# The block inverse of a chunked RWKV-7 recurrence on 32x32 tiles of TensorE, in a new order

## The chip, the cores and the metric

The kernel runs on one core of a Trainium2 chip. The metric is the device time of one execution in microseconds (us). TensorE (PE) does the matrix products and transposes, its weight loads are shown as PEld; VectorE is DVE, ScalarE is ACT, GpSimd is POOL, and SyncE (SP) issues the DMAs. Everything is computed in float32; an ordinary f32 product of the program appears in the profile as two matmul records, a transpose as one, and the large layers use split high and low parts.

## The reference, cut to what matters

One layer: RMSNorm, one input projection, then two head groups side by side (RWKV-7 time mixing and a windowed attention), an output projection, a SwiGLU feed-forward, and a final RMSNorm. The change touches the time mixing, which is a recurrence over 1024 tokens for 8 heads with a 64x64 state, and the final norm:

```python
def step(S, inp):
    r_t, w_t, k_t, v_t, kk_t, a_t = inp
    sa = jnp.einsum('bhvk,bhk->bhv', S, -kk_t)
    S = (S * w_t[:, :, None, :]
         + sa[..., None] * (kk_t * a_t)[:, :, None, :]
         + v_t[..., None] * k_t[:, :, None, :])
    return S, jnp.einsum('bhvk,bhk->bhv', S, r_t)
...
x = x + (jax.nn.silu(gate) * up) @ w_down[l]
return rmsnorm(x, norm_final_g)
```

## The kernel before, in words

The tokens are taken in 8 tiles of 128. In a tile the term `sa` of each token depends on those of the tokens before it, so a unit triangular 128x128 matrix per head has to be inverted: `NB[:, h, 1, :]` holds its off-diagonal part. Only the inverses of the two 64x64 blocks on the diagonal are needed, since the second half of a tile is solved from the first by products with `NB` (lines 1493 to 1516). They are built in levels. The 16x16 diagonal blocks of all heads, 64 of them, are inverted on DVE with one block per partition (`lanes`, line 1613); then the level of 16 and the level of 32 join blocks with two products each on PE (`corners`, `updates`, lines 1410 and 1419).

The way to and from `lanes` goes through DRAM, because partitions change. `gather` (line 1326) writes `NB` to a scratch and reads the 16x16 blocks into `LA`. `scatter` (line 1340) writes the inverses and their transposes (`LM`) to `inv_scratch`, waits for that, and reads back the block diagonal matrices `X` (line 1351) and `XT` (line 1354). SP issues these in program order, then the next tile of values `vtk` (line 1370) and of decays `sgt` (line 1365), which queue behind them.

A level does, for all 8 heads as whole 128x128 products (helper `four`, line 1400, called for heads 0 to 3 and 4 to 7 with a PSUM bank each): T = NB' X on PE, masked to the corner blocks by DVE into `Ts` (line 1604), Y = Ts' XT on PE, added to `XT` by DVE (line 1611). Between the levels `X` is remade from `XT` by PE transposes (line 1407) and ACT copies (line 1547).

The order of the work of a tile is written out by hand in each engine's program, and each engine runs its own in order:

- PE (line 1452): level 16; transposes of the last tile's output (`outputs`, line 1433); transposes of `XT`; cumulative decays of tile t+2 (line 1254); level 32; R = alpha S + KB vtk (lines 1476, 1479); first part of O (line 1485); U low (1493); rho S into O (1497); R high (1501); kt vtk into the state (1511); U high (1514); products `k0`, `k1` (1518); state (1523); O (1527); `following` (line 1441): transposes to tokens, `k2`, `k3`, and `b0` to `b3` of tile t+2 (line 1271).
- DVE (line 1691): corners, `normalise`, updates, `outputs`, corners, updates, `prepare` of tile t+2 (line 1291), `lanes` of tile t+1, masks of `k` into `KB` (line 1321), the new state, mean and variance of O, and last the four masks of `b` into `NB`.
- ACT (line 1558): the copies of `X`, the exponentials of tile t+2 (line 1277), the copies of R and U halves (1570, 1572, 1547), the scaled state (1584), squares of O.

The waits are on counters per PSUM bank: a job claims its bank when the job before it there was read (`claim`), and the table `order5` (line 1221) gives each job its bank. R needs `s_S` (the scaled state) and `s_vtk`; `corners` needs X; `updates` needs XT; `lanes` needs LA.

At the very end of the kernel the output is brought from features to tokens by PE transposes (`by_tokens`, line 2349), ACT squares and sums each 128x512 block (`square`, line 2428), and two row-groups of tiles get their root, inverse and scale (lines 2434, 2525, 2530, 2537).

## Time and profile before

| | us |
|---|---|
| three runs | 1330.05, 1324.71, 1329.82 (median 1329.82) |
| the profiled execution | 1324.93 |
| span of its instructions | 1323.0 |
| the recurrence, about | 340 to 574 in the span |
| mean granted TensorE clock | 0.994 of full speed |

The span runs from the first to the last instruction; 1.9 us of the execution lie around it. Start times in the profile count from the span's start. A row of the timeline joins consecutive instructions of one kind: its start, the time from the first one's start to the last one's end, and in brackets the idle time of the engine before it with what ended it.

### The profile page before, as it was taken

Reading aid. Unit: us, or ns where it says so; the run is one execution under the profiler, and the core shown is the slowest. Engines: PE = TensorE matmul, PEld = TensorE weight load, DVE = VectorE, ACT = ScalarE, POOL = GpSimd, SP = SyncE. Lnnn points to the kernel's source line nnn. Section 1 sums busy time; section 2 is a strip of 40 time slices with the busy share of each in tenths; the row PEclk is TensorE's granted clock in tenths of the full one; section 3 lists DMA queues with packets and bytes.
Section 4 is the critical chain, followed back from the end, with each engine's and each line's share of the span. In section 5 each row is a group of like instructions: output and inputs, shape, how many; then the busy total and the mean of one; then the engine's idle time right before and its main releaser. Section 6 shows DMA issues by size and latency. Waiting matters only on the chain.

```text
span 1323.0 us, 18110 instructions
## 1 busy us (share of the span) xinstructions
PE 1275.8 (96%) x6973; PEld 1057.7 (80%) x6973; DVE 853.1 (64%) x1308; ACT 479.3 (36%) x847; POOL 254.3 (19%) x196
## 2 busy tenths in 40 slices
PE   7999999989899999999999999999999999999996
PEld 6888888655698888888878888888888888888885
DVE  6865623399778787744476656566777676546765
ACT  6100032488422232234363333333333334333334
POOL 0476600034300000000003331332233200000001
PEclk9999999999999999989999999999999999999998
DMA  5576532200322333333214123214544567766643
GB/s 222 173 246 232 207 121 92 104 2 17 80 71 71 75 103 94 115 123 127 80 48 127 52 93 96 83 62 159 175 141 162 191 222 293 250 210 209 210 140 135
DMA packets 117232, 179.05 MB, mean 135 GB/s; under 512 B 30368, under 2 KB 59040, under 8 KB 116896
## 3 DMA queue, kind: packets, MB, share of 16 engines
q1 hardware_dynamic: 117152, 177.96, 41.0%
q8 instruction: 53, 0.87, 0.3%
q14 instruction: 27, 0.22, 0.0%
HBM read 123.90 MB, written 53.49 MB: 134 GB/s over the span
## 4 chain that ended last, share of the span: by engine, by line
PE 88%; DVE 7%; issue 2%; DMA 2%; ACT 2%; POOL 0%; DVEq 0%; SPq 0%; ACTq 0%; POOLq 0%
PE bank L2317 28%; PE bank L369 21%; PE bank L2417 15%; PE bank L1400 4%; PE bank L474 2%; PE bank L383 2%; PE bank L1271 1%; PE bank L1527 1%; PE bank L1485 1%; PE bank L1479 1%; DVE scores L1178 1%; PE bank L992 1%; PE bank L1497 1%; PE bank L1514 1%; PE bank L1501 1%
## 5 line engine op out<-in xcount | busy, mean ns | idle before, releaser
L2317 PE MATMUL bank<-thi,ahi 128*128 128x512 f32 x320 | 124.5, 389 | 0.0
L2317 PE MATMUL bank<-tlo,ahi 128*128 128x512 f32 x320 | 124.5, 389 | 0.0
L2317 PE MATMUL bank<-thi,alo 128*128 128x512 f32 x320 | 124.5, 389 | 0.0
L2417 PE MATMUL bank<-ch,dwh 128*128 128x512 f32 x308 | 120.3, 391 | 0.6 <-DVE dwl L1995 0.6
L2417 PE MATMUL bank<-ch,dwl 128*128 128x512 f32 x308 | 119.9, 389 | 0.0
L2417 PE MATMUL bank<-cl,dwh 128*128 128x512 f32 x308 | 119.8, 389 | 0.0
L348 DVE TENSOR_TENSOR ring_wlo<-ring_raw,ring_whi 128x1024 fp32r<-128x1024 f32 x30 | 40.6, 1352 | 121.9 <-ACT ring_whi L342 121.9
L369 PE MATMUL bank<-hhi,ring_whi 128*128 128x512 f32 x288 | 114.4, 397 | 0.0
L369 PE MATMUL bank<-hhi,ring_wlo 128*128 128x512 f32 x288 | 112.2, 390 | 0.0
L369 PE MATMUL bank<-hlo,ring_whi 128*128 128x512 f32 x288 | 112.1, 389 | 0.0
L2317 PE MATMUL bank<-x1hi,ahi 128*128 128x512 f32 x240 | 93.4, 389 | 0.0
L2317 PE MATMUL bank<-x1lo,ahi 128*128 128x512 f32 x240 | 93.4, 389 | 0.0
L2317 PE MATMUL bank<-x1hi,alo 128*128 128x512 f32 x240 | 93.4, 389 | 0.0
L342 ACT ACTIVATE ring_whi<-ring_raw 128x1024 fp32r<-128x1024 f32 x30 | 31.6, 1057 | 153.8 <-PE bank L369 142.2
L1991 ACT ACTIVATE dwh<-dwr 128x1408 fp32r<-128x1408 f32 x28 | 38.7, 1382 | 112.7 <-PE bank L2417 108.1
L2317 PEld LDWEIGHTS bank<-thi,alo 128*128 128x128 f32 x320 | 60.1, 188 | 12.6
L2317 PEld LDWEIGHTS bank<-thi,ahi 128*128 128x128 f32 x320 | 60.1, 188 | 12.5
L2317 PEld LDWEIGHTS bank<-tlo,ahi 128*128 128x128 f32 x320 | 60.1, 188 | 12.4
L2417 PEld LDWEIGHTS bank<-ch,dwh 128*128 128x128 f32 x308 | 57.8, 188 | 12.9 <-DVE dwl L1995 1.0
L2417 PEld LDWEIGHTS bank<-ch,dwl 128*128 128x128 f32 x308 | 57.8, 188 | 12.1
L2417 PEld LDWEIGHTS bank<-cl,dwh 128*128 128x128 f32 x308 | 57.8, 188 | 11.8
L369 PEld LDWEIGHTS bank<-hhi,ring_whi 128*128 128x128 f32 x288 | 54.1, 188 | 11.9 <-issue 1.0
(336 smaller groups left out, 2862.2 us busy)
## 6 DMA issues: line engine op xcount, KB each, us to landing
hraw<-hid_scratch SPq DMA_DIRECT2D x12, 1024.0 KB, 5.7
hid_scratch<-hid SPq DMA_DIRECT2D x22, 512.0 KB, 6.1
hid_scratch<-rt SPq DMA_DIRECT2D x11, 1024.0 KB, 4.7
dwr<-down_sums SPq DMA_DIRECT2D x16, 704.0 KB, 4.2
ring_raw<-in_w_in SPq DMA_DIRECT2D x20, 512.0 KB, 4.3
raw_a<-in_w_gate_up SPq DMA_DIRECT2D x20, 512.0 KB, 4.4
raw_b<-in_w_gate_up SPq DMA_DIRECT2D x20, 512.0 KB, 5.2
dwr<-in_w_down SPq DMA_DIRECT2D x12, 704.0 KB, 4.1
```

The costliest lines, as they stand in the source:

```text
L342: act.activation(self.ring.hi[:, s, 0:self.kt, :], self.ring.raw[:, s, 0:self.kt, :], ACT.Copy).then_inc(self.ring.hi_ready, 1)
L348: dve.tensor_tensor(self.ring.lo[:, s, 0:self.kt, :], self.ring.raw[:, s, 0:self.kt, :], self.ring.hi[:, s, 0:self.kt, :].bitcast(F32), AL ...
L369: mm = pe.matmul(o[:, :], wpart[:, s, k, :], apart[:, k, c], start=i == 0, stop=i == n - 1)
L383: mm = pe.matmul(bank[self.J.bank_of[f"{s}{half}"]][:, :], wpart[:, s, ks[n], :], apart[:, ks[n], c], start=n == 0 and i == 0, stop=n == l ...
L474: mm = pe.matmul(b[:, :], wpart[:, s, k, :], apart[:, k, c], start=k == 0 and i == 0, stop=k == KD - 1 and i == 2)
L992: mm = pe.matmul(bank[6][HD * e:HD * e + HD, p * P:(p + 1) * P], vt[:, t + j, (p // 2) * HD:(p // 2 + 1) * HD], pt[:, p % 2, j, e, :], sta ...
L1178: ins = dve.tensor_tensor_reduce(sc[:, h, c0:BAND], b[:, i * BAND + c0:(i + 1) * BAND], bias[:, h, c0:BAND], HD ** -0.5, snk[:, h:h + 1], ...
L1271: mm = pe.matmul(b[e][:, i * 2 * P:(i + 1) * 2 * P].rearrange("p (a n) -> p a n", a=2), src[r, 2 * g + i, tok(t)], rho_alpha(t, r, 2 * g + ...
L1400: mm = pe.matmul(b[:, j * P:(j + 1) * P], lhs(4 * g + j), rhs(4 * g + j), start=j == 0, stop=j == 3, skip_group_check=True)
L1991: act.activation(dw_hi[m % 2][:, :, :], dw_raw[m % 2][:, :, :], ACT.Copy).then_inc(ring2.hi_ready, 1)
L2317: mm = pe.matmul(b[:, :], w[:, k, :], m[:, k, :], start=opens and k == 0 and i == 0, stop=not (j, n) in parts and k == 3 and i == 2, skip_ ...
L2417: mm = pe.matmul(b[:, :], w[m % 2][:, k, :], a[:, k, :], start=opens and k == 0 and i == 0, stop=name not in PART2 and k == KF - 1 and i = ...
```

## The change

The inverse is kept as two 64x64 blocks per head (`X` and `XT` have 64 columns, in place of 128), and its products are made on 32x32 tiles of the array, for each head four or two products that sit on different row and column groups (`blocks_of`). Level 16 also updates `X` by products of its own (job `x1`), which replace the eight transposes and the two ACT copies. Level 32 needs no mask, and its result is copied rather than added. ACT takes the copy `t2` of level 32. The masks of level 16 become one operation with a factor per partition. The reads of `X` and `XT` become two DMAs each, of 64 partitions with 64 columns per head. On PE, R moves between the first corner products and the first updates (for tile 0 ahead of both), the first part of O, with the outputs of the last tile, between the updates and the second corners, the cumulative decays behind those, and rho S ahead of U low. On DVE the masks of `b` move from the end of a tile's work to behind the next tile's first corner. At the end of the kernel three of the four 128-column parts of the last blocks are transposed two steps earlier and squared while PE works on, so that 128 columns are left to square after the last product. Left out below: the constants, the new sizes of tiles and semaphore counts, two places where the slice of `XT` follows its new width, and renamed jobs in waits.

```diff
@@ -1220,11 +1214,9 @@
         order5 = plan_cum(1) + plan_k(0) + plan_next(0) + plan_b(1)
         for t in range(NT):
-            order5 += [("t10", t, 0), ("t11", t, 6), ("y10", t, 4), ("y11", t, 5)]
+            order5 += [("t1", t, 1), ("R", t, 0), ("y1", t, 4), ("x1", t, 6), ("O", t, 5)]
             order5 += [("ot", t - 1, 7)] if t else []
-            order5 += [("x10", t, 2), ("x11", t, 3)] + plan_cum(t + 2)
-            order5 += [("t20", t, 0), ("t21", t, 6), ("y20", t, 4), ("y21", t, 5)]
-            order5 += [("R", t, 0), ("O", t, 5), ("U", t, 2)]
+            order5 += [("t2", t, 2)] + plan_cum(t + 2) + [("y2", t, 4), ("U", t, 2)]
             order5 += ([("S", t, 3)] if t < NT - 1 else []) + plan_k(t + 1) + plan_next(t + 1) + plan_b(t + 2)
         C = Plan(order5 + [("ot", NT - 1, 7)])
@@ -1340,18 +1332,21 @@
             def scatter(t):
                 sp.wait_ge(s_inv16, t + 1)
                 if t:
-                    sp.wait_ge(s_xt, 16 * t)
+                    sp.wait_ge(s_xt, 32 * t)
                 sp.dma_start(bass.AP(d_i.tensor, 0, [[IMG2, 64], [P, 2 * BLK], [1, BLK]]),
                              LM.rearrange("p (r j) -> p r j", j=BLK)).then_inc(s_img2, 16)
                 if t:
-                    C.result(sp, "t21", t - 1)
+                    C.result(sp, "t2", t - 1)
                 else:
                     A.result(sp, "rn", NT - 1)
                 sp.wait_ge(s_img2, 16 * t + 16)
-                sp.dma_start(X[:, :, :], bass.AP(d_i.tensor, P, [[2 * P, P], [8 * IMG2, H], [1, P]])).then_inc(s_xl, 16)
-                if t:
-                    C.result(sp, "U", t - 1)
-                sp.dma_start(XT[:, :, :], bass.AP(d_i.tensor, 0, [[2 * P, P], [8 * IMG2, H], [1, P]])).then_inc(s_xt, 16)
+                for m, o, done in ((X, P, s_xl), (XT, 0, s_xt)):
+                    if t and m is XT:
+                        C.result(sp, "U", t - 1)
+                    for q in range(2):
+                        sp.dma_start(m[q * HD:(q + 1) * HD, :, :],
+                                     bass.AP(d_i.tensor, o + q * (2 * P + 1) * HD, [[2 * P, HD], [8 * IMG2, H], [1, HD]])
+                                     ).then_inc(done, 16)
             A.result(sp, f"sc{NP - 1}", NT - 1)
             sp.dma_start(sgt[:, :], sg_dram[tok(1), :]).then_inc(s_sgt, 16)
@@ -1401,27 +1396,50 @@
                                    skip_group_check=True)
                 return mm
...
+            def blocks_of(b, count, lhs, rhs, groups):
+                n = len(groups) * H
+                for h in range(H):
+                    for g in groups:
+                        lo, ro = lhs(g, h), rhs(g, h)
+                        to = g[2]
+                        mm = pe.matmul(b[32 * to:32 * to + 32, h * count:(h + 1) * count] if len(ro.shape) == 2 else
+                                       b[32 * to:32 * to + 32, h * count:(h + 1) * count].rearrange("p (a w) -> p a w", a=2),
+                                       lo, ro, start=h == 0, stop=h == H - 1, skip_group_check=True)
+                return mm
+            def rows(g):
+                return slice(32 * g, 32 * g + 32)
+            FOUR = [(g, g % 2, g) for g in range(4)]
             def corners(n, t):
...
+                if n == 1:
+                    b = C.claim(pe, "t1", t)
+                    pe.wait_ge(s_xl, 32 * t + 32)
+                    C.done(blocks_of(b, 16, lambda g, h: NB[t % 2][rows(g[0]), h, 1, rows(g[0])],
+                                     lambda g, h: X[rows(g[0]), h, 32 * g[1]:32 * g[1] + 16], FOUR), "t1", t)
+                else:
+                    b = C.claim(pe, "t2", t)
+                    C.emptied(pe, "x1", t)
+                    C.done(blocks_of(b, 32, lambda g, h: NB[t % 2][rows(g[0]), h, 1, rows(g[2])],
+                                     lambda g, h: X[rows(g[0]), h, 0:32], [(0, 0, 1), (2, 0, 3)]), "t2", t)
             def updates(n, t):
...
+                C.emptied(pe, f"t{n}", t)
+                if n == 1:
+                    b = C.claim(pe, "y1", t)
+                    C.done(blocks_of(b, 32, lambda g, h: Ts1[rows(g[0]), h, :],
+                                     lambda g, h: XT[rows(g[0]), h, :].rearrange("p (a w) -> p a w", a=2)[:, :, 16:32], FOUR),
+                           "y1", t)
+                    b = C.claim(pe, "x1", t)
+                    C.done(blocks_of(b, 16, lambda g, h: XT[rows(g[0]), h, 0:32],
+                                     lambda g, h: Ts1[rows(g[0]), h, 0:16], [(0, 0, 0), (2, 0, 2)]), "x1", t)
+                else:
+                    C.emptied(pe, "y1", t)
+                    b = C.claim(pe, "y2", t)
+                    C.done(blocks_of(b, 32, lambda g, h: Ts2[rows(g[0]), h, :],
+                                     lambda g, h: XT[rows(g[0]), h, 32:64], [(1, 0, 0), (3, 0, 2)]), "y2", t)
             def tokens(t):
@@ -1453,20 +1471,8 @@
                 more = t + 1 < NT
                 for g in range(4):
                     C.emptied(pe, f"b{g}", t)
-                corners(1, t)
-                pe.wait_ge(s_xt, 16 * t + 16)
-                updates(1, t)
                 if t:
...
+                    corners(1, t)
                     pe.wait_ge(s_S, t)
                 pe.wait_ge(s_vtk, 16 * t + 16)
                 for g in range(4):
...
                                    start=False, stop=False, skip_group_check=True)
                 mm.then_inc(s_r, 1)
+                if not t:
+                    corners(1, t)
+                pe.wait_ge(s_xt, 32 * t + 32)
+                updates(1, t)
                 bo = C.claim(pe, "O", t)
                 for h in range(H):
                     pe.matmul(bo[:, h * HD:(h + 1) * HD], KB[:, h, 0, :], vtk[:, h * HD:(h + 1) * HD], start=h == 0,
                               stop=False, skip_group_check=True)
...
+                if t:
+                    outputs(t - 1)
+                corners(2, t)
+                if t + 2 < NT:
+                    cumulative(pe, t + 2)
+                updates(2, t)
                 for p in range(NP):
                     pe.matmul(bo[:, p * P:(p + 1) * P], rho(t, p), S[:, p, :], start=False, stop=False,
                               skip_group_check=True)
+                bu = C.claim(pe, "U", t)
+                C.emptied(pe, "y2", t)
+                pe.wait_ge(s_rlow, t + 1)
+                for h in range(H):
+                    mm = pe.matmul(bu[low, h * HD:(h + 1) * HD], XT[low, h, :], rs_[low, h * HD:(h + 1) * HD],
+                                   start=h == 0, stop=h == H - 1, skip_group_check=True)
+                mm.then_inc(s_u, 1)
                 pe.wait_ge(s_ulow, t + 1)
                 for h in range(H):
                     mm = pe.matmul(br[high, h * HD:(h + 1) * HD], NB[t % 2][low, h, 1, high],
...
                 if last:
                     mix_high(act, 0)
-                keep_x("x1", t)
-                if last:
+                    C.result(act, "x1", t)
                     mix_high(act, 1)
-                if t + 2 < NT:
-                    exponentials(act, t + 2, 0, 1)
-                if last:
                     mix_high(act, 2)
                 act.wait_ge(s_r, t + 1)
                 act.activation(rs_[low, :], bank[0][low, :], ACT.Copy).then_inc(s_rlow, 1)
+                keep("t2", t, row(Ts2[:, :, :]), cols=32 * H)
+                if t + 2 < NT:
+                    exponentials(act, t + 2, 0, 1)
                 act.wait_ge(s_u, t + 1)
                 act.activation(us_[low, :], bank[2][low, :], ACT.Copy).then_inc(s_ulow, 1)
...
-                    b = C.result(dve, f"y{n}{g}", t).rearrange("p (h n) -> p h n", h=4)
-                    v = halves(XT[:, 4 * g:4 * g + 4, :], n, 1)
-                    C.read(dve.tensor_tensor(v, halves(b, n, 1), v, ALU.add), f"y{n}{g}", t)
+            def first_corners(t):
+                b = C.result(dve, "t1", t)[:, 0:16 * H].rearrange("p (h n) -> p h n", h=H)
+                C.read(dve.tensor_scalar(Ts1[:, :, 0:16], b, cst[:, C_PAIR + 2:C_PAIR + 3], None, ALU.mult), "t1", t)
+            def first_updates(t):
+                b = C.result(dve, "y1", t)[:, 0:32 * H].rearrange("p (h a n) -> p h a n", h=H, a=2)
+                v = XT.rearrange("p h (a n) -> p h a n", a=2)[:, :, :, 16:32]
+                c = C.result(dve, "x1", t)[:, 0:16 * H].rearrange("p (h n) -> p h n", h=H)
+                C.read(dve.tensor_tensor(X[:, :, 0:16], c, X[:, :, 0:16], ALU.add), "x1", t)
+                C.read(dve.tensor_tensor(v, b, v, ALU.add), "y1", t)
+            def last_updates(t):
+                b = C.result(dve, "y2", t)[:, 0:32 * H].rearrange("p (h n) -> p h n", h=H)
+                dve.tensor_copy(XT[0:32, :, 32:64], b[0:32, :, :])
+                C.read(dve.tensor_copy(XT[64:96, :, 32:64], b[64:96, :, :]), "y2", t)
             def lanes(t):
@@ -1687,21 +1694,20 @@
             A.emptied(dve, "g", NT - 1)
             dve.wait_ge(s_gm, NT)
             dve.wait_ge(s_z5, 8)
-            masked(dve, "b", NB[1], 1, 0, 1, 2, 3)
             for t in range(NT):
                 last = t == NT - 1
-                corners(1, t)
+                first_corners(t)
+                if t + 1 < NT:
+                    masked(dve, "b", NB[(t + 1) % 2], t + 1, 0, 1, 2, 3)
                 if t:
                     normalise(t - 1)
-                updates(1, t)
+                first_updates(t)
                 if t:
                     outputs(t - 1)
                 if last:
                     mix_low(dve, 0)
-                corners(2, t)
-                if last:
                     mix_low(dve, 1)
-                updates(2, t)
+                last_updates(t)
                 if not last:
                     if t + 2 < NT:
                         prepare(dve, t + 2)
@@ -1734,8 +1740,6 @@
                     masked(dve, "k", KB, t + 1, 2, 3)
                 dve.wait_ge(s_osq, t + 1)
                 dve.tensor_reduce(var, osq[:, :, :], AX_X, ALU.add).then_inc(s_var, 1)
-                if t + 2 < NT:
-                    masked(dve, "b", NB[t % 2], t + 2, 0, 1, 2, 3)
             OUT.split_lo(dve, 1, 0)
             normalise(NT - 1)
             outputs(NT - 1)
...
@@ -2351,10 +2355,14 @@
             pe.wait_ge(s_added, {(1, 1): 4, (1, 0): 8, (0, 0): 12, (0, 1): 12 + end}[half, g])
             for n in range(4):
                 b = D2.bank(f"f{half}{g}", n) if first else D2.claim(pe, f"f{half}{g}", n)
+                if first:
+                    pe.wait_ge(s_sq8, 12 + n + 1)
                 for q in range(first, end):
                     mm = pe.transpose(b[:, q * P:(q + 1) * P], blocks[half, g][q][:, n * P:(n + 1) * P], ident)
                 if end == 4:
                     D2.done(mm, f"f{half}{g}", n)
+                else:
+                    mm.then_inc(s_part, 1)
         def stage8_sync(sp):
             def residual(i):
@@ -2411,7 +2419,7 @@
                 for k in range(KF):
                     if q == 0 and k % 4 == 0:
                         pe.wait_ge(s_cl, 3 * j + k // 4 + 1)
-                    if m == 4 * len(TURN) - 1 and k == KF - 2:
+                    if m == 4 * len(TURN) - 1 and k == 7:
                         by_tokens(pe, 0, 1, 0, 3)
                     for i, (w, a) in enumerate(((dw_hi, hi), (dw_hi, lo), (dw_lo, hi))):
                         mm = pe.matmul(b[:, :], w[m % 2][:, k, :], a[:, k, :], start=opens and k == 0 and i == 0,
                 act.activation(fin[:, t, g * HALF:(g + 1) * HALF], b[:, :], ACT.Square, accum_out=st[:, g, t:t + 1]
+                               ).then_inc(s_sq8, 1)
+            def square_three(n):
+                act.wait_ge(s_part, len(parts) + 12 + n + 1)
+                act.activation(fin[:, n, HALF:HALF + 3 * P], D2.bank("f01", n)[:, 0:3 * P], ACT.Square,
+                               accum_out=st[:, 4, n:n + 1]).then_inc(s_sq8, 1)
+            def square_last(n):
+                b = D2.result(act, "f01", n)
+                act.activation(fin[:, n, HALF + 3 * P:D], b[:, 3 * P:HALF], ACT.Square, accum_out=st[:, 1, n:n + 1]
                                ).then_inc(s_sq8, 1)
...
...
                     root(0)
                 if m == 27:
                     first_columns(0)
+                    for n in range(4):
+                        square_three(n)
             for n in range(3):
-                square(0, 1, n)
+                square_last(n)
             root(1)
-            square(0, 1, 3)
+            square_last(3)
             first_columns(1)
@@ -2555,6 +2575,8 @@
                     dve.wait_ge(s_res[1], 16 * 7 + 16)
                     order(dve.tensor_tensor(a, a, res[1][:, :], ALU.add))
                 combine(m)
+            dve.wait_ge(s_sq8, 16)
+            order(dve.tensor_tensor(st[:, 0, 0:4], st[:, 0, 0:4], st[:, 4, 0:4], ALU.add))
             total(1)
             inverse(1)
             last_columns(0)
```

## Rows read from the trace of the kernel before

**Rows 1.** The page: busy us, share of the span, instructions, of each engine.

```profile
PE 1275.8 (96%) x6973; PEld 1057.7 (80%) x6973; DVE 853.1 (64%) x1308; ACT 479.3 (36%) x847; POOL 254.3 (19%) x196
```

**Rows 2.** Stretches: us, busy us of the engines with instructions, PE clock, DMA share, GB/s.

```profile
340.00:569.00 229.00, 215.84 (x1984) 198.33 (x1983) 171.97 (x372) 63.61 (x165) 17.69 (x20) 1.00 0.34 89
569.90:576.70 6.80, 6.25 (x23) 5.67 (x24) 4.07 (x6) 4.08 (x5) 0.00 (x0) 0.50 0.26 72
```

**Rows 3.** Waits of SP, then of PE, in the recurrence: total us, times, longest us.

```profile
SPq L1344 <- DVE LM L1664: 108.2, 8, 14.8
...
PE bank L1400 <- DMA X<-inv_scratch: 3.2, 7, 1.3
```

**Rows 4.** Timeline of SP around the loads of tiles 4 and 5.

```profile
462.73 0.38 SPq L1351 DMA_DIRECT2D X<-inv_scratch  x1
...
463.78 1.34 SPq L1370 DMA_DIRECT2D vtk<-v_scratch  x1
...
487.80 0.58 SPq L1344 DMA_DIRECT2D inv_scratch<-LM  x1
491.09 0.38 SPq L1351 DMA_DIRECT2D X<-inv_scratch  x1
```

**Rows 5.** DMA issues of the recurrence: count, KB each, median us from issue to landing.

```profile
X<-inv_scratch SPq DMA_DIRECT2D x8, 512.0 KB, 4.1
XT<-inv_scratch SPq DMA_DIRECT2D x8, 512.0 KB, 5.5
...
n_scratch<-NB SPq DMA_DIRECT2D x7, 512.0 KB, 3.2
...
vtk<-v_scratch SPq DMA_DIRECT2D x7, 256.0 KB, 5.5
...
LA<-n_scratch SPq DMA_DIRECT2D x7, 64.0 KB, 2.7
```

**Rows 6.** Timeline of DVE in the same tile.

```profile
461.58 0.84 DVE L1720 TENSOR_TENSOR Sn<-bank,S 64x256 f32<-64x256 f32 x2
...
466.94 2.56 DVE L1321 COPY_PREDICATED NB<-cst,bank 128x512 f32<-128x512 uint32 x4
469.40 0.73 DVE L1604 TENSOR_TENSOR Ts<-bank,cst 128x256 f32<-128x256 f32 x2
...
478.08 0.68 DVE L1297 TENSOR_TENSOR ab<-ab,einv 128x512 f32<-128x512 f32 x1
```

**Rows 7.** Timeline of PE in that tile and the one before it.

```profile
451.79 1.95 PE L1485 MATMUL bank<-vtk,KB 128*128 128x64 f32 x16
453.67 1.14 PE L1493 MATMUL bank<-rs,XT 64*64 64x64 f32 x16
...
466.98 1.13 PE L1400 MATMUL bank<-X,NB 128*128 128x128 f32 x8 [0.29 <-DMA X<-inv_scratch]
468.33 1.16 PE L1400 MATMUL bank<-X,NB 128*128 128x128 f32 x8 [0.22 <-DVE NB L1321]
```

**Rows 8.** Timeline of PE before the recurrence: products on parts of the array.

```profile
264.04 1.57 PE L944 MATMUL bank<-kk,att 64*128 64x192 f32 x16
...
276.27 0.67 PE L992 MATMUL bank<-pt,vt 128*64 128x128 f32 x8
```

**Rows 9.** Timeline of PE at the end of the last tile.

```profile
566.81 1.14 PE L1501 MATMUL bank<-us,NB 64*64 64x64 f32 x16
568.63 1.14 PE L1514 MATMUL bank<-rs,XT 64*64 64x64 f32 x16 [0.68 <-ACT rs L1547]
570.46 3.67 PE L1527 MATMUL bank<-us,NB 128*128 128x64 f32 x16 [0.68 <-ACT us L1547]
```

**Rows 10.** Timeline of ACT and DVE: a copy of 128 columns, and the kernel's end.

```profile
462.45 1.28 ACT L1584 ACTIVATE S<-Sn,facs 128x128 f32<-128x128 f32 x4 [2.69 <-DVE Sn L1720]
...
1312.83 0.60 ACT L2431 ACTIVATE fin<-bank 128x512 f32<-128x512 f32 x1 [7.23 <-PE bank L2355]
...
1313.41 0.59 ACT L2431 ACTIVATE fin<-bank 128x512 f32<-128x512 f32 x1
```

73 lines of the change are left out of this document (10 added, 63 removed).

## The prediction, made before the changed kernel ran

> **What bounds the kernel now.** First the page: PE is busy for 96% of the span [rows 1], but the large layers make most of that, and the change leaves them alone. So the second view is the stretch of the recurrence: 229 us in which PE shows 216 us busy at the full clock and DVE 172 us [rows 2]. Busy PE is modelled and does not say that PE is the limit, so the third view is who waits. SP waits 108 us in all, 8 times, for the inverses that DVE makes in `lanes`, and PE waits for X in 7 of the tiles, 3.2 us in all [rows 3]. Short waits of PE on a load that itself waited for DVE point to a cycle through DVE, DRAM and PE, with PE almost as full as the cycle is long.
>
> I follow that cycle once, from the load of X for one tile to the next: issued at 462.73, and again at 491.09, so 28.36 us [rows 4]. X lands 4.1 us after its issue [rows 5], at 466.83. The products of both levels and their DVE steps follow, until `prepare` starts at 478.08 [rows 6]: 11.25 us. `prepare` and `lanes` take until the write of the inverses is issued at 487.80 [rows 4, 6]: 9.72 us. That write and its wait take until 491.09: 3.29 us [rows 4]. The four parts add up to 28.36 us. Only what shortens one of them shortens a tile; work taken from PE outside them is worth nothing while PE waits for X. The change leaves the 9.72 and the 3.29 as they are, because `lanes` still comes behind `last_updates` and `prepare` in DVE's program. It touches the 4.1 and the 11.25.
>
> **The load of X.** 1024 pieces of 512 bytes become 1024 of 256, in two issues, the second some 0.4 us behind the first (one issue takes 0.38 us [rows 4]). Bounds: no gain, 4.1 us, if pieces count and not bytes; 2.7 us, as LA, which has 1024 pieces of 64 bytes [rows 5], at the other end. I take 3.4, half-way, since 256 bytes lie between: gain 0.7. vtk now has two more issues ahead of it and half the bytes. Now it lands 5.5 us after 463.78 [rows 4, 5], at 469.3, 2.5 us after X; R needed it late. In the new order R is next after the first corners. With half the bytes of X and XT in front I put its landing 1.7 us behind X (bounds 0.8 and 2.7). This wait is new, and the updates, O, the second corners and the cumulative decays stand behind it on PE.
>
> **The products on 32x32 tiles.** Records before: 16 each for two corners and two updates, 8 transposes: 72. After: 64 (t1), 64 (y1), 32 (x1), 32 (t2), 32 (y2): 224. The 16 records of a 128-wide product take 1.88 us from their start to the next group's, 0.11 each with 0.1 for the change of form; 16 of 64x64 take 1.14, 0.06 each once the last one's own 0.2 is taken off [rows 7]. Both go with the columns, so I extend it to 0.03 us for 32 columns: an estimate. What decides is whether products on different parts of the array overlap. No row has 32x32. But 16 records of 64 rows, whose weights are as wide as those of the 0.11 us records and whose moving side is wider, take 1.57 us, less than 0.09 each, and 8 records on alternate column halves take 0.67, about 0.055 each, where the same moving width alone takes 0.11 [rows 8]. So two parts work at once, by rows and by columns. I take two tiles at 0.016 us a record and four at 0.014 (not below what two column halves already show by much, since issue costs too): t1 0.9 us, y1 0.9, x1, t2 and y2 0.5 each, 3.3 in all against 72 x 0.11 = 7.9 before. Bounds: 224 x 0.008 = 1.8, and 224 x 0.06 = 13.4, the smallest product that the trace has, with nothing beside it.
> The Trainium skill, "TensorEngine Tiling (Array Packing)", Key Properties, says that tiles load and multiply in parallel, but also that a change of tiling mode drains the engine; the trace agrees with the first for two tiles, and no run here shows the second for 32x32. I put 0.15 us for each change of form, a little over the 0.1 above, and there are six more of them per tile.
>
> **The 11.25 us, step by step (time from X's landing).** t1 0.1 to 1.0; DVE masks it by 1.5, now ahead of the four masks of `b`: before, those 2.56 us came first, the mask ran only at 469.40 and PE's second half was held by them [rows 6, 7]. R waits for vtk, 1.75, and with 24 records of 0.11 and the changes of form ends at 4.7. y1 to 5.7, x1 to 6.2. O, 16 records, to 8.15. Outputs, 4 records, to 8.6. t2 to 9.25. Decays, 8 records, to 10.3; ACT's copy of t2 (128x256) and the exponentials lie beside that. y2 to 10.95; the two DVE copies, near 0.4 each by the 64x256 row [rows 6], end by 11.9. So `prepare` starts 11.9 after the landing against 11.25: what 32x32 tiles save (4.6) and the masks free (1.3) is spent on R (2.8), O (1.8), the wait for vtk (0.7) and the changes of form (0.9); part of these hid behind DVE's turns before. DVE loses half of the corner work and ACT the X copies, at no value: neither is late. The masks of `b` end at 4.05, and the gather that follows needs 3.2 and 2.7 [rows 5] and its issues, to 10.5, before `lanes` at 14.3: hidden.
> A tile: 3.4 + 11.9 + 9.72 + 3.29 = 28.3, or 0.05 less than now; with the uncertainty of 0.5 us either way from each of the load, vtk and issue, I take 28.1, **0.3 less**. Behind y2, PE has rho S, the U halves, the state, O and `following`: the 13.0 us from U low at 453.67 to the idle before 466.98 [rows 7] less the 1.1 of rho S (8 records and the change of form), from 12.15 on; plus 0.9 for U low's copy on ACT, which rho S no longer covers, and some 1.5 of waiting for DVE, which reads the state only behind `lanes`, before kt can be transposed. That ends near 26.5 of 28: PE now idles about 1.5 us before X. R and O taken out of that part are what makes this room, and it is worth nothing while X comes last.
>
> **The ends.** Tile 0: R runs before X lands, so the part to `prepare` is shorter by R but for the masks of `b`, now inside it: about 0.8, and 0.7 for the load: 1.5. Tile 7: nothing is loaded behind it, so R, O and rho S, already done, are worth their time: U low starts some 2 us sooner even with two `mix_low` in DVE's way; 1.8 after ACT's copy is exposed. The end of the kernel: each square after the last product goes from 0.58 us (1312.83 to 1313.41) to some 0.3, the size of a 128-column copy [rows 10]; three squares stand ahead of the root, and DVE's new addition costs 0.2: 0.9 gained, in chain. The earlier transposes only swap places with products.
>
> **The sum.** 6 x 0.3 + 1.5 + 1.8 + 0.9 = 6.0 us, against 1324.93: 1318.9. That execution stands 4.9 us under the median of the runs shown, which lie at 1324.7 once and at 1330 twice. From the median the same sum gives 1323.8. I say 1321, half-way.
>
> **Rivals.**
> A. The 32x32 products do not overlap (they share a PSUM bank, which the row halves of rows 8 do not). At 0.03 us a record t1 ends at 2.1, y1 and x1 take 3.0 in place of 1.4, t2 and y2 1.0 in place of 0.5 each: `prepare` starts 3.0 later, 7 tiles, 21 us: 1342, **slower**. It decides from 0.020 us a record on: 0.005 more on the 160 records behind vtk takes the 6.0 us of the sum away. For it: no row has four tiles. Against it: rows 8, both ways.
> B. The clock falls. Its one fall in the recurrence came at 569.9, to half, behind 64x64 products with waits of 0.68 us between them, and lasted 6.8 us [rows 2, 9]. There the last 16 records of O took 3.67 us in place of the 1.95 of 16 records of their shape [rows 7, 9]. Now each tile has such a stretch twice: from the wait before X through t1 to vtk, 3 us with little work, and U low, its copy, R high. If it falls behind the second, PE's slack of 2 to 3 us takes most of it; if behind the first, R and O, 4.4 us at full clock, take up to 4.4 more. At 1 to 2 us a tile: +7 to +14, so 1328 to 1335, no change or a little slower.
> The Trainium skill, "TensorE: Matmul & The Clock Gate", Part 1, has the clock drop to half after an idle stretch of PE and return when it is busy. That is this rival; its own figures are not used in it, and that the 0.68 us waits sufficed here shows that light work counts too.
> C. The cycle is shorter than I think: X and vtk land 0.5 sooner, records take 0.008: 27.2 a tile, 7 x 1.1 + 4 = 12 us gained: 1313 from the profiled execution.
> D. The change is the same products in another order and the cycle holds exactly: the ends alone, 4.2 us.
>
> **Chances.** Forecast and D together, 1315 to 1326: 0.48; C: 0.17; B: 0.15; A: 0.20, of which 0.05 beyond 1345. A measurement of this kernel can tell about 0.5% from no change, 6.6 us. My sum lies just inside that: of the forecast's 0.48 I count 0.24 as faster by more, with C 0.41; same: 0.24 and 0.09 of B, 0.33; slower: 0.06 of B and A's 0.20, 0.26. The range, 1309 to 1345, takes in C and all of A but its upper end.
>
> **What would show it.** The new timeline should have t1 (64 records) in about 0.9 us and y1 the same; 2 us or more is A. SP's loads of X should be 28.1 apart, X landing 3.4 after its issue, PE waiting more than 1 us for X in each tile and some for vtk before R. `prepare` should start 11.9 after X lands. The granted clock of the recurrence should stay at 1.00; 0.9 or less is B. U low of tile 7 should start 2 us sooner after its X. The forecast is wrong in kind if `lanes` waits for LA, or if PE no longer waits for X.

## The result and the profile after

The changed kernel takes 1352.63 us, the median of four runs (1350.58 to 1362.54), against 1329.40 (1324.71 to 1330.05) for the kernel before: a ratio of 1.0193, 95% interval 1.0143 to 1.0243. It is slower by 23 us, where 1321 was forecast. The profiled execution took 1362.54 us (span 1360.6, mean granted clock 0.941), so its trace shows some 10 us more loss than the median. Here and in the table below a ratio leaves out executions more than 1.5% above the fastest of their kernel (three of hold2, one each of o_behind, dense and twice), and a median keeps them.

The page, first its engines, then the clock in 40 slices of 34 us:

```profile
PE 1297.0 (95%) x8189; PEld 1069.7 (79%) x8189; DVE 842.8 (62%) x1285; ACT 475.7 (35%) x847; POOL 252.4 (19%) x196
...
PEclk9999999999876885859999999999999999999999
```

Against [rows 1] PE has 1216 instructions more and 21 us more of busy time. The clock row shows where: it is far below full in the recurrence and nowhere else. The stretches show how (us, busy us of PE, PEld, DVE, ACT and POOL, clock, DMA share, GB/s), most of the recurrence first and then two of its parts:

```profile
350.00:570.00 220.00, 199.46 (x2754) 177.57 (x2751) 135.37 (x301) 45.79 (x124) 11.03 (x12) 0.74 0.23 55
422.00:452.70 30.70, 29.46 (x294) 26.95 (x295) 15.36 (x36) 4.33 (x13) 0.00 (x0) 0.50 0.13 26
517.60:555.00 37.40, 36.72 (x330) 33.33 (x330) 17.97 (x42) 7.32 (x20) 0.00 (x0) 0.50 0.18 41
```

The first row reads 0.74 where [rows 2] had 1.00. The other two are whole stretches at half clock: PE is shown busy in over 95% of them and the clock stays down all the same. Seven such stretches, of 30.7, 3.4, 30.7, 6.8, 3.4, 37.5 and 37.5 us, make 150 us at half clock in the recurrence; before there was one of 6.8. They start at 360.6, 415.2, 422.0, 480.1, 510.8, 517.6 and 579.0.

What the tiles cost shows on SP, two loads of X apart (start, us, engine, line, operation):

```profile
412.48 0.60 SPq L1336 DMA_DIRECT2D inv_scratch<-LM  x1
415.78 1.25 SPq L1347 DMA_DIRECT2D X<-inv_scratch  x2
...
418.43 0.62 SPq L1365 DMA_DIRECT2D vtk<-v_scratch  x1
...
452.13 1.25 SPq L1347 DMA_DIRECT2D X<-inv_scratch  x2
```

36.3 us for this tile, where [rows 4] had 28.4; all the intervals are 31.7, 33.6, 36.3, 29.7, 29.2, 35.6 and 32.1. PE in two neighbouring tiles. The clock is full from 391.3 to 415.2, at half for 3.4 us, full for 3.4 us, and at half from 422.0 on:

```profile
392.24 0.73 PE L1406 MATMUL bank<-X,NB 32*32 32x16 f32 x64
397.07 2.00 PE L1495 MATMUL bank<-vtk,KB 128*128 128x64 f32 x16
399.44 0.69 PE L1406 MATMUL bank<-X,NB 32*32 32x32 f32 x32
...
414.60 0.66 PE L1448 MATMUL bank<-cst,arv 128*128 128x128 f32 x4 [2.28 <-DVE Sn L1726]
415.18 2.08 PE L1263 MATMUL bank<-arv 64*128 64x256 f32 x8
417.05 2.67 PE L1263 MATMUL bank<-arv,ab 64*128 64x256 f32 x16
419.84 0.72 PE L1406 MATMUL bank<-X,NB 32*32 32x16 f32 x64
422.56 2.05 PE L1482 MATMUL bank<-S,arv 128*128 128x128 f32 x8 [2.00 <-DMA vtk<-v_scratch]
429.67 3.67 PE L1495 MATMUL bank<-vtk,KB 128*128 128x64 f32 x16
434.13 1.06 PE L1406 MATMUL bank<-X,NB 32*32 32x32 f32 x32
```

O's 16 records take 2.00 us in one tile and 3.67 in the next, the 32 records of t2 0.69 and 1.06. The first, short fall comes behind PE's wait of 2.28 us for DVE. Between the two falls PE works on the products of `b` without a stop (there is no wait for X here), does 0.72 us of 32x32 products, and waits 2.00 us for vtk; the long fall starts 0.6 us before that wait ends. The waits of PE in the recurrence (total us, times, longest):

```profile
PE bank L1448 <- DVE Sn L1726: 6.9, 3, 2.3
PE bank L1406 <- DMA X<-inv_scratch: 6.0, 1, 6.0
PE bank L1482 <- DMA vtk<-v_scratch: 5.9, 5, 2.0
PE bank L1516 <- ACT us L1582: 5.4, 8, 0.7
```

The one wait for X, of 6.0 us, is that of the last tile: PE stands idle from 576.5 to 582.5, and the last long stretch at half clock starts inside it, at 579.0.

And the landings (count, KB, median us from issue), to set beside [rows 5]:

```profile
X<-inv_scratch SPq DMA_DIRECT2D x16, 128.0 KB, 3.0
...
vtk<-v_scratch SPq DMA_DIRECT2D x7, 256.0 KB, 3.5
```

The clock is not all of it. One tile shows the cycle with the clock full from its first product, at 487.0, until 510.8. Its X is issued at 481.85, and the next at 511.0, 29.2 us later and 0.8 more than before. PE in it:

```profile
487.04 0.73 PE L1406 MATMUL bank<-X,NB 32*32 32x16 f32 x64
488.32 1.13 PE L1482 MATMUL bank<-S,arv 128*128 128x128 f32 x8 [0.56 <-DMA vtk<-v_scratch]
```

R starts 6.5 us after the issue of X, when vtk has landed.

The kernel's end became 1.04 us shorter: from the start of the last transposes to the end of DVE's last scaling it takes 4.98 us (1351.03 to 1356.01), and took 6.02 before.

```profile
1351.03 0.66 PE L2361 MATMUL bank<-cst,c 128*128 128x128 f32 x4 [1.58 <-DVE c L2534]
1351.39 0.28 ACT L2449 ACTIVATE fin<-bank 128x128 f32<-128x128 f32 x1 [3.67 <-PE bank L2361]
...
1354.60 1.41 DVE L2558 SCALAR_TENSOR_TENSOR fin<-bank,st,gfin 128x512 f32<-128x512 f32 x2
```

### The profile page after: what moved, and what is told of

Read it like the earlier page. It is cut to its first block, busy times and chain, and to the rows that moved or that the text cites. A ratio compares the mean times of both kernels' runs of the same rounds, so it can differ in the third digit from the quotient of the medians.

```text
span 1360.6 us, 20489 instructions
## 1 busy us (share of the span) xinstructions
PE 1297.0 (95%) x8189; PEld 1069.7 (79%) x8189; DVE 842.8 (62%) x1285; ACT 475.7 (35%) x847; POOL 252.4 (19%) x196
## 4 chain that ended last, share of the span: by engine, by line
PE 81%; DVE 8%; DMA 6%; ACT 2%; issue 2%; SPq 1%; DVEq 0%; ACTq 0%
PE bank L2321 27%; PE bank L363 20%; PE bank L2425 13%; PE bank L468 2%; PE bank L377 2%; PE bank L1406 2%; PE bank L1495 1%; PE bank L1263 1%; DMA vtk<-v_scratch 1%; PE bank L1485 1%; DMA inv_scratch<-LM 1%; SPq L1347 1%; PE bank L986 1%; PE bank L1251 1%; DVE scores L1172 1%
## 5 line engine op out<-in xcount | busy, mean ns | idle before, releaser
L336 ACT ACTIVATE ring_whi<-ring_raw 128x1024 fp32r<-128x1024 f32 x30 | 31.6, 1056 | 152.6 <-PE bank L363 142.2
L363 PEld LDWEIGHTS bank<-hlo,ring_whi 128*128 128x128 f32 x288 | 54.1, 188 | 12.0 <-issue 1.0
```

Of the source, the lines that this page charges most:

```text
L336: act.activation(self.ring.hi[:, s, 0:self.kt, :], self.ring.raw[:, s, 0:self.kt, :], ACT.Copy).then_inc(self.ring.hi_ready, 1)
L363: mm = pe.matmul(o[:, :], wpart[:, s, k, :], apart[:, k, c], start=i == 0, stop=i == n - 1)
```

## The experiments

The clock was plainly in the loss; open was what let it fall, and what the change is worth without. It could be the waits that the new order opens on PE (for vtk, for X, for DVE ahead of kt); the new places of R and O; or the 32x32 products themselves, which need few columns of a small part of the array in place of the whole. The expectations number the theories: by theory 1 the time goes with the clock, by theory 2 with the length of the cycle and the clock follows, by theory 3 the 32x32 products let the clock fall wherever PE waits. Filler products are an identity against constants into a bank that is free; they do nothing useful.

| kernel | median us | ratio to before (95%) | clock of the profiled execution | of 350 to 570 |
|---|---|---|---|---|
| changed kernel | 1352.63 | 1.0193 (1.0143 to 1.0243) | 0.941 | 0.74 |
| fill | 1343.31 | 1.0131 (1.0114 to 1.0148) | 0.969 | 0.88 |
| vtk_first | 1333.23 | 1.0058 (1.0038 to 1.0078) | 0.965 | 0.84 |
| o_behind | 1339.70 | 1.0081 (1.0053 to 1.0108) | 0.954 | 0.80 |
| old_order | 1391.15 | 1.0488 (1.0444 to 1.0532) | 0.917 | 0.64 |
| o_fill | 1330.84 | 1.0045 (1.0012 to 1.0078) | 0.978 | 0.91 |
| o_wide | 1326.42 | 1.0012 (0.9986 to 1.0037) | 0.982 | 0.93 |
| o_cover | 1341.92 | 1.0143 (1.0080 to 1.0206) | 0.960 | 0.83 |
| o_all | 1325.98 | 0.9998 (0.9982 to 1.0015) | 0.979 | 0.91 |
| hold | 1334.06 | 1.0056 (1.0037 to 1.0075) | 0.972 | 0.91 |
| best | 1333.46 | 1.0071 (1.0045 to 1.0098) | 0.983 | 0.93 |
| hold2 | 1332.35 | 1.0041 (1.0020 to 1.0062) | 0.980 | 0.93 |
| best2 | 1331.84 | 1.0041 (1.0025 to 1.0058) | 0.974 | 0.90 |
| dense | 1340.15 | 1.0093 (1.0074 to 1.0112) | 0.988 | 0.98 |
| twice | 1424.97 | 1.0735 (1.0702 to 1.0768) | 0.914 | 0.66 |

Each ratio is to the kernel before on the same chip, whose medians were 1324.97 to 1326.56 for the experiments. One of the six executions of twice took 3016.39 us; the others lie between 1414.14 and 1428.05. The three longest executions of hold2, 1355.42 to 1363.51 us, had its lowest clocks, 0.954 to 0.959. They show the very loss that is studied here, so its median says more than its ratio. All eight kernels with filler that were to be faster came out above the times that theory 1 gave them: fill 1315 to 1330, o_fill 1305 to 1325, o_wide 1305 to 1315, o_all 1300 to 1312, hold 1320 to 1327, hold2 1316 to 1324, best 1319 to 1324, best2 1308 to 1320.

### fill: six filler products ahead of the wait for X and six ahead of the wait for vtk

```diff
                 b = C.claim(pe, "t1", t)
+                fill(b, 6 if t else 0)
                 pe.wait_ge(s_xl, 32 * t + 32)
...
+            br = C.claim(pe, "R", t)
+            fill(br, 6 if t else 0)
             pe.wait_ge(s_vtk, 16 * t + 16)
```

> Six idle 128x128 products (12 records, 1.3 us at full clock) before the wait for X and six before the wait for vtk, into banks that the next job overwrites. They do no useful work. Theory 1, the clock: the changed kernel's tiles are no longer than before at full clock (27.6 us against 28.4), and its 23 us are lost because light products and waits let the clock fall. Then the granted clock of the recurrence is at least 0.95 here (0.73 in the changed kernel), and the time is 1315 to 1330. Theory 2, the length: the tiles are longer for the 32x32 products, the wait for vtk and the order, and the clock is a by-product. Then the time stays above 1340 even at a clock of 0.95.

The same window as above:

```profile
350.00:570.00 220.00, 198.12 (x3028) 177.36 (x3028) 145.40 (x320) 49.03 (x131) 12.87 (x14) 0.88 0.26 61
```

Added work made the kernel 9 us faster, with the clock at 0.88 for 0.74: what PE does between its useful products is part of the cause. Whether it is the wait that goes or the whole-array work that comes, this run can't tell. It came back only in part: the tiles took 30.0 to 30.1 us (447.0, 477.0, 507.1, 537.2), since in these tiles the changed kernel has no wait for X that the filler ahead of t1 could cover, and the clock still fell for 3.4 us in most tiles, beside PE's wait of 2.3 us for DVE ahead of kt.

### vtk_first: the load of vtk is issued ahead of X and XT

```diff
             sp.dma_start(bass.AP(d_i.tensor, 0, [[IMG2, 64], [P, 2 * BLK], [1, BLK]]),
                          LM.rearrange("p (r j) -> p r j", j=BLK)).then_inc(s_img2, 16)
             if t:
+                C.result(sp, "S", t - 1)
+                sp.dma_start(vtk[:, :], v_dram[tok(t), :]).then_inc(s_vtk, 16)
                 C.result(sp, "t2", t - 1)
...
                 scatter(t + 1)
-                C.result(sp, "S", t)
-                sp.dma_start(vtk[:, :], v_dram[tok(t + 1), :]).then_inc(s_vtk, 16)
```

> vtk is loaded ahead of X (SP issues it while it waits for the inverses' write), nothing else. It takes away the wait of R for vtk, 2.0 us in a full-clock tile. Theory 1 (clock): the light stretch from the wait for X to R is 2 us shorter, so the clock falls in fewer tiles; clock of the recurrence 0.78 to 0.95, time 1325 to 1345. Theory 2 (length): the wait itself is the loss, 2 us in 7 tiles: about 1338 at an unchanged clock of 0.73 to 0.78.

```profile
350.00:570.00 220.00, 193.94 (x3083) 172.73 (x3084) 150.72 (x330) 52.01 (x135) 12.87 (x14) 0.84 0.28 70
```

The load now runs while SP waits for the write of the inverses, so R finds it. That is 19 us off the changed kernel. In the middle of this run the tiles are 27.6 us long (439.8, 467.4, 495.0, 522.7), against 29.2: 1.6 in each of 7, or 11 us, is the cycle, and the clock gives the rest. The clock still falls for 3.4 us in each, next to the wait of PE for DVE ahead of kt:

```profile
466.23 0.66 PE L1448 MATMUL bank<-cst,arv 128*128 128x128 f32 x4 [2.30 <-DVE Sn L1726]
```

### o_behind: with vtk first, O goes back behind the second updates

```diff
-            bo = C.claim(pe, "O", t)
-            for h in range(H):
-                pe.matmul(bo[:, h * HD:(h + 1) * HD], KB[:, h, 0, :], vtk[:, h * HD:(h + 1) * HD], start=h == 0,
-                          stop=False, skip_group_check=True)
             if t:
                 outputs(t - 1)
             corners(2, t)
             if t + 2 < NT:
                 cumulative(pe, t + 2)
             updates(2, t)
+            bo = C.claim(pe, "O", t)
...
```

> As vtk_first, and the first part of O goes back behind y2 on PE, where it stood before. Theory 1 (clock): a stretch of nothing but 32x32 products and waits opens between the first updates and y2, so the clock falls at least as often as with vtk_first, and the time is not below it: 1340 to 1355. Theory 2 (length): O (1.8 us) leaves the path to lanes, 1 to 1.8 us in 7 tiles off vtk_first: 7 to 12 us below it.

Both sides at once. Where the clock is full a tile takes 25.8 to 26.6 us (383.9, 410.5, 436.4), the shortest seen, since O is out of the cycle; where it is half a tile takes 33 to 36. The clock is down more often (0.80). The median is 6 us above that of vtk_first, but the intervals of the two overlap and its four executions run from 1333.21 to 1354.42, so it is only shown that nothing was gained.

### old_order: 32x32 products in the order of the kernel before, R and O behind the second updates, vtk as in the change, ACT's copy of R low behind that of t2

```diff
+            corners(1, t)
+            pe.wait_ge(s_xt, 32 * t + 32)
+            updates(1, t)
             if t:
-                corners(1, t)
+                outputs(t - 1)
+            corners(2, t)
+            if t + 2 < NT:
+                cumulative(pe, t + 2)
+            updates(2, t)
+            if t:
                 pe.wait_ge(s_S, t)
...
```

> The 32x32 products, the two-part loads and DVE's order of the changed kernel, but R and O on PE behind y2 as before, and ACT's copy of R low behind that of t2. It tells the order from the form of the products. Theory 1 (clock): all light products stand in one stretch, so the clock falls in every tile: 0.70 or less in the recurrence, 1345 to 1370. Theory 2 (length): R and O leave the path to lanes, which then waits for nothing else: a tile of about 25 us, 1300 to 1315.

```profile
350.00:570.00 220.00, 200.09 (x2380) 182.09 (x2380) 121.64 (x270) 40.97 (x113) 9.20 (x10) 0.64 0.21 50
```

SP's loads of X:

```profile
451.49 1.25 SPq L1347 DMA_DIRECT2D X<-inv_scratch  x2
...
488.91 1.25 SPq L1347 DMA_DIRECT2D X<-inv_scratch  x2
```

The worst of these four, and periodic: 37.4 us a tile from the second on, of which 27.3 at half clock. Here all five groups of small products stand in a row, with little else and with PE's waits for DVE between them, those for the masks of `b` and, six times, up to 1.2 us for `on`:

```profile
PE bank L1406 <- DVE NB L1313: 8.4, 7, 1.3
```

No wait for vtk is left. So R and O between the steps are no cause of the falls: with these products the change's order is 39 us better than the old one. In the middle tiles no wait of PE is over 1.2 us, and the clock is still at half for most of the time. That speaks for the small products. But it does not show them at work alone, since the kernel before has no wait over 0.4 us in its middle tiles: the steps on DVE and ACT stayed, and shorter products leave more of them uncovered.

### o_fill and o_wide: o_behind with filler ahead of X, six products of 128 columns, or two of 512

```diff
             b = C.claim(pe, "t1", t)
+            fill(b, 2 if t else 0)
             pe.wait_ge(s_xl, 32 * t + 32)
...
             corners(1, t)
+            C.emptied(pe, "kt", 0)
+            fill(bank[3], 2)
         pe.wait_ge(s_xt, 32 * t + 32)
```

> o_behind, with six 128x128 filler products ahead of the wait for X (its idle time there is 1.7 us at full clock) and five behind tile 0's first corner. Filler lies in idle time only, so it can help through the clock alone. Theory 1 (clock): clock of the recurrence (350 to 570) from 0.80 to 0.93 or more, tiles of 25.8 us where the clock holds, time 1305 to 1325. Theory 2 (length): no change from o_behind, 1335 to 1345. Theory 3, new (the products themselves): the clock falls because of the 32x32 products between the updates and y2, where PE is not idle; then filler before X changes the clock by less than 0.05.

> The same places as o_fill with two filler products of 512 moving columns each (1.7 us), in place of six of 128. If what the clock answers to is columns moved and not busy time, this holds it better than o_fill, at 0.95 or more and 1305 to 1315; if busy time, the two are alike within 5 us.

The diff is that of o_wide; o_fill has 6 and 5 products of 128 columns there. Filling one wait a tile brings 9 and 13 us over o_behind, and the clock to 0.91 and 0.93. That wide products are the better filler is not shown: the medians are 4.4 us apart and the intervals overlap. Ten runs of o_fill spread from 1324.59 to 1344.33, of o_wide from 1322.53 to 1335.38: whether and when the clock falls differs from run to run.

### o_cover and o_all: kt vtk moved into the wait for ACT's copy of U low, without and with the filler of o_wide

```diff
             mm.then_inc(s_u, 1)
-            pe.wait_ge(s_ulow, t + 1)
-            for h in range(H):
-                mm = pe.matmul(br[high, h * HD:(h + 1) * HD], NB[t % 2][low, h, 1, high],
...
                     pe.matmul(b[:, c], kt_[:, c], vtk[:, c], start=p == 0, stop=False, skip_group_check=True)
+            pe.wait_ge(s_ulow, t + 1)
...
```

> o_behind, with the 8 full records of kt vtk moved ahead of R high, into the wait for ACT's copy of U low (0.68 us). No filler. Theory 1: the wait of 0.7 us between the two light 64x64 products is gone, clock 0.80 to 0.90 against 0.80, time 1325 to 1340. Theory 2 (length): PE is not last, so no change, 1335 to 1345.

> o_wide and o_cover together. Theory 1: clock 0.95 or more and the best time of all, 1300 to 1312, below the kernel before (1325.7) and the changed one. Theory 2: 1335 or more.

o_cover shows nothing against o_behind (1341.92 and 1339.70, intervals overlap), nor o_all against o_wide. But the waits for ACT did not go away. They moved one step on, to U high, which now waits for ACT's copy of R high (total us, times, longest, first in o_behind, then in o_cover):

```profile
PE bank L1516 <- ACT us L1582: 5.4, 8, 0.7
PE bank L1529 <- ACT rs L1562: 5.5, 8, 0.7
```

So whether this wait matters was not tested. o_all has the lowest median of all, and is level with the kernel before.

### hold and hold2: the changed order with vtk first, filler in the wait ahead of kt and ahead of X; then at both ends too

```diff
                 b = C.claim(pe, "t1", t)
+                fill(b, 1 if t else 0)
                 pe.wait_ge(s_xl, 32 * t + 32)
...
             for kind, m in (("bt", ab), ("kt", kT)):
+                if kind == "kt" and t:
+                    fill(C.claim(pe, "k2", t), 2)
                 b = C.claim(pe, kind, t)
```

> The changed kernel's own order, with vtk loaded ahead of X as in vtk_first, and filler where vtk_first's clock falls: two 512-column products (1.7 us) in the 2.3 us wait between the two transposes to tokens, where kt's bank is still read by DVE, and one before the wait for X. Theory 1 (clock): recurrence at 0.93 or more against vtk_first's 0.84, tiles of 27.5 to 28, 1320 to 1327, level with the kernel before. Theory 3 (the 32x32 products let it fall wherever filler stands): 0.88 or less, 1330 or more.

> hold, with filler where its clock still fell, at both ends: two 512-column products in tile 0's wait for prepare (1.8 us), one behind its first corner, three ahead of tile 7's wait for the masks of k (2.8 us), three of 128 columns in each of tile 7's waits of 0.68 us, and ACT's copy of t2 ahead of the third mix copy. Theory 1 (clock): the middle tiles stay at 27.5 us, tile 0 falls from 32.9 towards 29, the last stretch at half clock from 37 us to under 20: 1316 to 1324, at or below the kernel before (1325). If the ends stay at half clock, what lets it fall there is the light products and not the waits, and the time stays above 1328.

This was to measure the change at full clock. In hold the clock stays full from 385.6 to 552.9:

```profile
444.76 1.27 SPq L1349 DMA_DIRECT2D X<-inv_scratch  x2
...
472.17 1.26 SPq L1349 DMA_DIRECT2D X<-inv_scratch  x2
...
499.67 1.26 SPq L1349 DMA_DIRECT2D X<-inv_scratch  x2
```

27.4 and 27.5 us, for 28.4 before: with vtk ahead and the clock held, a tile of the changed order is 0.9 shorter. The time went in the first two tiles (32.9 and 31.2 us) and the last, with half clock for 23.9 us in the first and 37.5 in the last. hold2 puts filler there too, and lets ACT copy t2 of the last tile ahead of its third mix copy. It held the clock from 12.9 to 497.6 (tiles 28.5, 27.5, 27.5, 27.2, 27.6), then lost it for 27.3 us in a tile built like those before it, and in the last tile for 20.5:

```profile
488.20:520.50 32.30, 30.76 (x384) 26.76 (x380) 19.53 (x43) 6.17 (x17) 1.83 (x2) 0.65 0.22 52
460.80:488.20 27.40, 25.26 (x412) 21.00 (x410) 20.77 (x47) 7.09 (x20) 1.83 (x2) 1.00 0.27 62
```

That tile has something in its trace that the five before it have not. PE stops for 0.50 us in the middle of y1, with nothing in the profile that it waits for ("issue"), 1 us before the fall:

```profile
496.57 0.33 PE L1406 MATMUL bank<-XT,Ts 32*32 32x32 f32 x16 [0.50 <-issue]
```

Other kernels have such stops, too. In o_fill one of 2.16 us ends at 555.56, in best one of 0.67 at 552.21, in o_cover one of 1.21 at 451.49, and in each the clock is at half from within 1.3 us of it. Twelve runs of hold2 lie between 1328.04 and 1363.51.

### best and best2: o_all with less filler in the first tile, some in the last and an earlier copy of t2 on ACT there; then with hold2's ends, and O ahead of the second corners in the last tile

```diff
+            if not more:
+                C.emptied(pe, "kt", NT - 2)
+                fill(bank[3], 1)
             pe.wait_ge(s_ulow, t + 1)
```

> o_all with one filler product in place of two in tile 0, and the last tile mended: ACT copies t2 ahead of the third mix copy (PE waited 1.7 us for it), and one 512-column filler product stands in each of the three waits of 0.68 us for ACT's copies. Theory 1: the clock holds longer in tile 7 (it stood at half for 20 us there), 3 to 5 us below o_all, 1319 to 1324. If the filler in the last waits (0.86 us each) only delays, 1326 or more.

> o_all's order (26 us a tile at full clock) with the same mends at both ends; in tile 7 the first part of O stands ahead of the second corners. Theory 1: 1308 to 1320, below both kernels. If its clock is 0.975 or less, as in best (0.972), 1325 or more: over all runs so far a microsecond at half clock costs about 0.35 us.

Neither beats o_all or the kernel before. The profiled execution of best had the clock at 0.983 and a span of 1321.0, but its six runs go from 1323.05 to 1342.82.

### dense and twice: wide filler among the small products; and every small product issued twice

```diff
             updates(1, t)
+            fill(C.claim(pe, "O", t), 1)
...
             corners(2, t)
+            C.emptied(pe, "t1", t)
+            fill(bank[1], 1)
```

```diff
-                for h in range(H):
+                for h in [h for _ in range(2) for h in range(H)]:
```

> hold2, with one 512-column filler product more behind the first updates, behind the second corners and behind y2, so that no two groups of 32x32 products follow each other without a full one. It costs up to 2.6 us on each tile's path to lanes. If the light products let the clock fall (theory 3), the clock goes to 0.99 in nearly every run and the spread of hold2 (1328 to 1364) shrinks to a few us, at 1330 to 1340. If only waits do (theory 1 as first put), the clock and the spread stay as in hold2, and the time rises by 10 to 18 us.

> vtk_first, with every 32x32 product issued twice: the same result, 224 more light records a tile, some 2.5 us at full clock, and no wait more. If light products count for the clock as PE's work, the granted clock stays at vtk_first's 0.966 or rises, and the time rises by 2.5 us a tile and no more, 1345 to 1352. If they count as next to none (theory 3), the clock falls to 0.95 or less and the time goes to 1360 or more.

dense stands on hold2, twice on vtk_first:

```profile
350.00:570.00 220.00, 208.20 (x3104) 164.06 (x3102) 149.01 (x327) 51.65 (x135) 12.88 (x14) 0.98 0.28 70
```

```profile
350.00:570.00 220.00, 199.68 (x3513) 181.09 (x3514) 110.46 (x241) 37.22 (x101) 9.21 (x10) 0.66 0.21 49
```

Three more wide products a tile, of no use, bring the clock to 0.98 (five of its six runs are at 0.988 to 0.994 over the whole kernel, one at 0.978), and cost their own time: tiles of 28.9 to 31.6 us. The five runs lie between 1334.29 and 1342.61 us, the sixth at 1354.38. That fits theory 3, but wide filler also lengthens PE's work around the waits, so it does not prove it.

twice was to add small products and no wait. The clock falls from vtk_first's 0.84 to 0.66, for 92 us in all, but its trace breaks the premise. PE now stops in the middle of x1 in each of six tiles, for 2.2 to 2.6 us, and waits for nothing that the profile shows; with the stops of the ends that is 22.7 us in the window of 350 to 660, where vtk_first has 0.2:

```profile
PE bank L1406 <- issue: 22.7, 9, 6.6
437.72 0.75 PE L1406 MATMUL bank<-Ts,XT 32*32 32x16 f32 x38
440.76 0.87 PE L1406 MATMUL bank<-Ts,XT 32*32 32x16 f32 x25 [2.29 <-issue]
441.56 3.67 PE L1495 MATMUL bank<-vtk,KB 128*128 128x64 f32 x16
```

Each of the six falls between 402 and 605 starts within 1 us of the end of such a stop (here the clock is at half from 440.1). Each stop also begins within some 0.3 us of a DMA of the queue that the profile calls "instruction", one of 16 KB, and twice has 76 of these in the whole kernel where vtk_first has 62. So the doubled records seem to have outrun the loading of PE's program; that is an inference, and no run was made to separate it. The records cost time of their own as well, 128 of t1 1.26 us where 64 take 0.72:

```profile
432.48 1.26 PE L1406 MATMUL bank<-X,NB 32*32 32x16 f32 x128
```

The times at half clock sum to 236 us in the recurrence here and to 85 in vtk_first. twice shows what many more small records do to this kernel, but not that small products hold the clock down where PE is not stopped.

## Why the prediction was wrong

Two steps failed: a load that was mis-sized, and a rival that was priced too low.

**The cycle was the right thing to read.** Its parts at full clock, in hold's tile from 472.17 to 499.67, X's issue, t1, and `prepare`:

```profile
476.07 0.73 PE L1406 MATMUL bank<-X,NB 32*32 32x16 f32 x64 [0.56 <-DMA X<-inv_scratch]
```

```profile
486.64 0.69 DVE L1289 TENSOR_TENSOR ab<-ab,einv 128x512 f32<-128x512 f32 x1
```

t1 starts 3.90 after the issue, where 3.4 and 0.1 were forecast; `prepare` 10.57 after t1, where the forecast had 11.8 with 0.75 of waiting for vtk in it (t1 ends at 1.0, R starts at 1.75), so 11.05 without; then 13.03 to the next issue, for 9.72 and 3.29. Each part is within 0.5 us.

**The 32x32 products overlap**, and rival A falls. t1 takes 0.73 us and y1 0.72, against 0.9 each; x1, t2 and y2 0.65 to 0.69, against 0.5: together 3.5 for 3.3. The Trainium skill, "TensorEngine Tiling (Array Packing)", Key Properties, has tiles work in parallel; the trace agrees: the 64 records of y1, on four tiles, take 0.72 us, or 0.011 each, and the 32 of t2, as wide and on two tiles, 0.69.

**First failed step: the wait for vtk**, "I put its landing 1.7 us behind X (bounds 0.8 and 2.7)". With X at 3.4 that puts R at 5.15 after X's issue. It starts after 6.5, 6.3 and 6.8 (the issues of 481.85, 511.0 and 415.78). Four issues of 0.63 us now stand ahead of vtk's, not two more of 0.4: it goes out 2.65 after X's first, where it went out 1.05 after before [rows 4]. 6.5 and, as in hold, 9.66 from R to `prepare` and 13.03 make 29.2: the change as it stands lengthens the cycle by 0.8 us even where the clock is full, and the 0.3 a tile forecast as gained becomes 6 us lost over 7. vtk_first shows that the order of the issues is its cause.

**Second failed step: rival B**, "At 1 to 2 us a tile: +7 to +14, so 1328 to 1335", at a chance of 0.15. The mechanism was right. The price took a fall to be as long as the one of [rows 9], 6.8 us, with PE's slack to take it up. But the long falls last 31 and 37 us, and the tiles that they touch take 31.7 to 36.3, 2.5 to 7 more than 29.2. Nor is the slack there: kt waits 2.3 us for DVE where 1.5 was forecast, and in vtk_first the products of `b` end just as X lands. In the changed kernel PE waits for X once, in the last tile, and not in each tile as forecast; after a fall PE is what comes last, which the forecast named as a mistake in kind.

The sizes: over six executions of the changed kernel, from 1347.9 us at a clock of 0.957 to 1362.54 at 0.941, a line through them has 0.31 us of time for each us at half clock. Drawn on to the 16 us that the kernel before spends at half, it ends at 1317; the rows give 1325 + 6 - 1 = 1330 for a changed kernel at full clock. The line goes far past its points, so I take the clock's cost as 22 to 35 us, where 7 to 14 were priced. The price is not one number: the twelve executions of hold2, with 42 to 125 us at half, lie on a line of 0.42, the six of hold on one of 0.27. And it holds for this stretch alone. One execution of the kernel before had a mean clock of 0.943, as low as the changed kernel's, and took 1330.17 us, 4 more than its median; where it fell is not known, since its trace was not kept. The chance was too low for a reason that stood in the rows: two new waits a tile with 3 us of light work between them were forecast, and the 7.9 us of whole-array records that fell away were counted only as time saved. That these records had kept the clock up is likely by old_order and dense, but not shown, and neither is the forecast's remark that light work counts too.

The Trainium skill, "TensorE: Matmul & The Clock Gate", Part 1, has the clock drop after idle and return when PE is busy. The trace agrees with the first in part: falls come at stops of PE, but in the 8 us ahead of the fall of tile 0 the longest is of 1.30 us. With the second it does not agree, as the busy row goes: 29.46 of 30.70 us, all at half.

**The ends.** The kernel's end gave 1.04, against 0.9. Tiles 0 and 7, from which 1.5 and 1.8 were expected, ran mostly at half clock, so neither gain can be told from the loss. Tile 0's fall comes behind a wait of PE among its first small products:

```profile
356.83 0.73 PE L1406 MATMUL bank<-X,NB 32*32 32x16 f32 x64
358.85 0.71 PE L1406 MATMUL bank<-XT,Ts 32*32 32x32 f32 x62 [1.30 <-DVE NB L1313]
360.58 3.68 PE L1495 MATMUL bank<-vtk,KB 128*128 128x64 f32 x16
```

**Still open.** What exactly a fall hangs on, and how the spread between runs of one kernel comes about. The falls looked at here come at stops of PE: at waits in the changed kernel, and at stops without a visible wait in twice, hold2 and others. How much of this is the stop and how much the small products beside it was not separated, since whatever fills a wait also adds heavy work, and twice added stops. The changed kernel has but one stop without a visible wait, of 0.25 us in tile 0, so they do not explain its loss. That the small 64x64 products count as light as well, as [rows 9] suggest, was not tried. No version beat the kernel before.

## What to carry to other kernels

Before small-tile products take the place of whole-array ones, ask what else keeps TensorE's clock up in that stretch, and price a fall by the stretch it spreads over and not by the wait that starts it: here some 0.3 to 0.4 us for each us at half clock. When a load is split, count every issue ahead of the next load that someone waits for, and issue the one that the new order needs first ahead of them. Filler in the waits, with vtk first, won most of the loss back, but no version beat the kernel before. When an experiment multiplies instructions, look for stops of the engine without a visible wait before reading its result.
